# Gated linear attention: one pair product and one mask a level for both directions, carried state at the second level, and near and far pairs copied by ScalarE

### Which function is being tuned?

```python
def gla_chunk_scan(q, k, v, g, s0):
    ...
    def step(s, blk):
        qc, kc, vc, gc = blk
        b = jnp.cumsum(gc, axis=2)
        o = jnp.einsum('bhtk,bhkv->bhtv', qc * jnp.exp(b), s)
        diff = b[:, :, :, None, :] - b[:, :, None, :, :]
        decay = jnp.exp(jnp.where(lower_tri, diff, -jnp.inf))
        att = jnp.einsum('bhtk,bhsk,bhtsk->bhts', qc, kc, decay)
        o = o + jnp.einsum('bhts,bhsv->bhtv', att, vc)
        b_end = b[:, :, -1:, :]
        s = jnp.exp(b_end[:, :, 0, :, None]) * s + jnp.einsum('bhsk,bhsv->bhkv', kc * jnp.exp(b_end - b), vc)
        return s, o
...
def gla_bidirectional(lat, ctx):
    ...
    oc_f, sc_f = gla_chunk_scan(qc, kc, vc, gc[0], s0)
    oc_b, sc_b = gla_chunk_scan(rev(qc), rev(kc), rev(vc), rev(gc[1]), s0)
    ol_f, _ = gla_chunk_scan(ql, kl, vl, gl[0], sc_f)
    ol_b, _ = gla_chunk_scan(rev(ql), rev(kl), rev(vl), rev(gl[1]), sc_b)
    return ol_f + rev(ol_b), oc_f + rev(oc_b)
```

### What does the change do?

Both directions of a level now share one product: one factor buffer holds the keys' factors and another the queries', for the left half from one direction and the right half from the other, so that one product has the forward pairs in one corner and the backward pairs in the other, and one mask takes both. The level 64 comes first and needs no mask (ScalarE copies its two corners); the level 128 comes last and is copied by ScalarE. The exponents of the carried state are made at the start into a buffer of their own, and its products run after the second level in two PSUM banks of their own. Gate products stand ahead of the transposes of q and k, and exp and log run by halves. The squares of the attention heads move to ScalarE. A wait of the exponents of a level for the first products of the level before is new, as are the numbers of modulation steps after each level. The diff, cut:

```diff
-MOD_GATES, MOD_START, MOD_LEVEL = 1, 2, 2
+MOD_GATES, MOD_START = 1, 2
+MOD_LEVELS = [1, 2, 2, 2, 2, 2, 2, 0]
 GLA_H, GLA_DK, GLA_DV = 4, 64, 128
 GLA_GATE_NORM = 16.0
 GATE_RANK = 16
-LEVELS = [128, 64, 32, 16, 8, 4, 2, 1]
+LEVELS = [64, 32, 16, 8, 4, 2, 1, 128]
+MASKED = [m for m in LEVELS if m < 64]
+PLAIN = [n for n, m in enumerate(LEVELS) if m >= 64]
+N_MASKS = len(MASKED) * P
...
-    masks = np.zeros((2, 7, P, P))
-    for n, m in enumerate(LEVELS[1:]):
+    masks = np.zeros((len(MASKED), P, P))
+    for n, m in enumerate(MASKED):
         blk, right = p // (2 * m), (p // m) % 2
-        fwd = (blk[:, None] == blk[None, :]) & (right[:, None] == 0) & (right[None, :] == 1)
-        masks[0, n], masks[1, n] = fwd, fwd.T
+        masks[n] = (blk[:, None] == blk[None, :]) & (right[:, None] != right[None, :])
...
+        CARRY = Banks(bank[6:8], carry_full, carry_free)
+        def pair_bank(eng, fill):
+            eng.wait_ge(pairs_full, fill + 1)
+            return bank[fill % 4]
+        def level_fill(n, s, odd):
+            return 4 + 4 * n + 2 * s + odd
...
+        X_carry = hT_flat[:, 2048:4096]
...
+                log_exp()
+                for d in range(2):
+                    part = X[1][:, 1024 * d:1024 * (d + 1)]
+                    seen.next(gate_in)
+                    nc.scalar.activation(part, part, ACT.Exp).then_inc(gate_soft, 1)
+                    seen.next(gate_soft, 1 + d)
+                    nc.scalar.activation(part, part, ACT.Ln, bias=1.0).then_inc(gate_soft, 1)
                 mod_copy(mod_rows_late, MOD_GATES)
-                seen.next(gate_in)
-                log_exp()
-                nc.scalar.activation(X[1], X[1], ACT.Exp).then_inc(gate_soft, 1)
-                seen.next(gate_soft)
-                nc.scalar.activation(X[1], X[1], ACT.Ln, bias=1.0).then_inc(gate_soft, 1)
-                mod_copy(mod_rows_late)
-                for n in range(len(LEVELS) + 1):
+                act.wait_ge(a_free, whole["z", 0])
+                for t in range(NT):
+                    nc.scalar.activation(mix[:, t, 0:640], zs[0][:, t, 1536:2176], ACT.Square).then_inc(heads_squared, 1)
+                def exponent(xl):
                     seen.next(expo_in)
-                    nc.scalar.activation(X[n % 2], X[n % 2], ACT.Exp, scale=1.0 / GLA_GATE_NORM).then_inc(expo_out, 1)
-                    if n == 0:
-                        mod_copy(mod_rows_late, MOD_START - 1)
-                    if n >= 2:
-                        mod_copy(mod_rows_late, MOD_LEVEL)
-                for d in range(2):
-                    drain((kst[:, d].rearrange("p f j k -> p (f j k)"), lambda b: b[:, :], 1.0, None))
-                for d in range(2):
-                    drain(*[(state[64 * o:64 * o + 64, d].rearrange("p f (o v) -> p f o v", o=2)[:, :, o, :],
-                             lambda b, o=o: b[64 * o:64 * o + 64, :].rearrange("p (f o v) -> p f o v", f=2, o=2)[:, :, o, :], 1.0, None)
-                            for o in range(2)])
-                act.wait_ge(a_free, whole["z", 0])
+                    nc.scalar.activation(xl, xl, ACT.Exp, scale=1.0 / GLA_GATE_NORM).then_inc(expo_out, 1)
+                def quads(v):
+                    return v.rearrange("p (j h t) -> p j h t", j=2, h=2)
+                def near_pairs():
+                    for s in range(2):
+                        for odd in range(2):
+                            b = pair_bank(act, level_fill(0, s, odd))
+                            for o in range(2):
+                                keys, queries = slice(64 * o, 64 * o + 64), slice(64 - 64 * o, 128 - 64 * o)
+                                i = nc.scalar.activation(att_same[keys, s, :, odd::2, queries], quads(b[:, :])[keys, :, :, queries], ACT.Copy)
+                            i.then_inc(pairs_free, 1)
+                def far_pairs():
+                    for s in range(2):
+                        for odd in range(2):
+                            b = pair_bank(act, level_fill(len(LEVELS) - 1, s, odd))
+                            nc.scalar.activation(att_other[:, s, :, odd::2, :], quads(b[:, :]), ACT.Copy).then_inc(pairs_free, 1)
+                def carry_keys():
+                    for d in range(2):
+                        b = CARRY.filled_bank(act)
+                        nc.scalar.activation(kst[:, d].rearrange("p f j k -> p (f j k)"), b[:, :], ACT.Copy).then_inc(carry_free, 1)
+                def carry_state():
+                    for d in range(2):
+                        b = CARRY.filled_bank(act)
+                        for o in range(2):
+                            i = nc.scalar.activation(
+                                state[64 * o:64 * o + 64, d].rearrange("p f (o v) -> p f o v", o=2)[:, :, o, :],
+                                b[64 * o:64 * o + 64, :].rearrange("p (f o v) -> p f o v", f=2, o=2)[:, :, o, :], ACT.Copy)
+                        i.then_inc(carry_free, 1)
+                exponent(X[0])
+                mod_copy(mod_rows_late, 1)
+                exponent(X[1])
+                exponent(X_carry)
+                near_pairs()
+                mod_copy(mod_rows_late, MOD_START - 1)
+                exponent(X[0])
+                carry_keys()
+                mod_copy(mod_rows_late, MOD_LEVELS[0])
+                carry_state()
+                mod_copy(mod_rows_late, MOD_LEVELS[1])
+                for n in range(3, len(LEVELS)):
+                    exponent(X[n % 2])
+                    mod_copy(mod_rows_late, MOD_LEVELS[n - 1])
+                far_pairs()
...
-                for col in (0, 256):
-                    head_features(lambda t, f: z[:, t, col + f * P:col + (f + 1) * P], 2, NT)
-                A.drained(pe)
                 seen.next(mod_ready)
                 gw = sm("gate_w", "p (d n) -> p d n", d=2)
-                for d in range(2):
-                    if d == 1:
-                        mod_late(MOD_GATES)
+                def gate_products(d):
                     for f in range(2):
                         b = V.take(pe)
                         nc.tensor.matmul(b[:, :], gw[:, d, f * P:(f + 1) * P], lrT, start=True,
                                          stop=True).then_inc(v_full, 1)
+                gate_products(0)
+                for col in (0, 256):
+                    head_features(lambda t, f: z[:, t, col + f * P:col + (f + 1) * P], 2, NT)
+                gate_products(1)
+                mod_late(MOD_GATES)
+                A.drained(pe)
                 def pair_products(blocks):
@@ -1608,53 +1669,59 @@
                     pair_products([(lambda f: kT[:, f, :], lambda f: qT[:, f, :], sl, sl) for sl in at])
                 mod_late(MOD_START)
                 tile = [slice(0, P), slice(P, S)]
-                for n, m in enumerate(LEVELS):
+                def level(n):
                     seen.next(level_ready)
-                    xl = X[n % 2].rearrange("p (d f s t) -> p d f s t", d=2, f=2, s=2)
-                    def src(d, s):
-                        return lambda f: xl[:, d, f, s, :]
-                    if m == P:
-                        for s in range(2):
-                            pair_products([(src(d, s), src(d, s), tile[d], tile[1 - d]) for d in range(2)])
-                        continue
+                    if n in PLAIN or n - 1 in PLAIN:
+                        G.drained(pe)
+                    xl = X[n % 2].rearrange("p (w f s t) -> p w f s t", w=2, f=2, s=2)
+                    far = LEVELS[n] == P
+                    for s in range(2):
+                        pair_products([(lambda f: xl[:, 0, f, s, :], lambda f: xl[:, 1, f, s, :], tile[j], tile[1 - j if far else j])
+                                       for j in range(2)])
+                xi = X_carry.rearrange("p (w f t) -> p w f t", w=4, f=2)
+                def carried():
+                    seen.next(level_ready)
                     for d in range(2):
-                        for s in range(2):
-                            pair_products([(src(d, s), src(d, s), tile[j], tile[j]) for j in range(2)])
-                            if s == 1:
-                                mod_late(1)
+                        b = CARRY.take(pe)
+                        for f in range(2):
+                            for j in range(2):
+                                o = (f * 2 + j) * P
+                                i = nc.tensor.transpose(b[:, o:o + P], xi[:, d, f, j * P:(j + 1) * P], ident)
+                        i.then_inc(carry_full, 1)
+                    mod_late(MOD_LEVELS[1] - 1)
+                    for d in range(2):
+                        b = CARRY.take(pe)
+                        for f in range(2):
+                            for j in range(2):
+                                i = nc.tensor.matmul(b[:, f * 256:(f + 1) * 256], kst[:, d, f, j, :],
+                                                     z[:, 2 + j, 512 + f * 256:512 + (f + 1) * 256], start=(j == 0), stop=(j == 1))
```

(148 more changed lines are left out.)

### What does the profiler show before the change?

One profiled execution on the slowest core, in us unless ns is written; L12 is line 12 of the kernel. 1 busy time (PEld: TensorE's weight loads), 2 busy tenths in 40 slices (PEclk: granted clock), 3 DMA queues, 4 the chain that ended last, 5 costly groups with the idle time before them and its releaser, 6 DMA issues.

```text
span 1885.1 us, 23138 instructions
## 1 busy us (share of the span) xinstructions
PE 1671.5 (89%) x9028; PEld 1284.3 (68%) x9028; DVE 1143.6 (61%) x1802; ACT 1031.0 (55%) x1847; POOL 156.4 (8%) x157
## 2 busy tenths in 40 slices
PE   5998788988799994789899999978999889999988
PEld 2775546775577773667687777856878657777766
DVE  1223995444588886685489997436854465355453
ACT  4223224635388884566577775526655546446572
POOL 0000010001200002110004332000010010000000
PEclk9999888999899997899999999997999999999998
DMA  8345689011799997210478774531045314414511
GB/s 329 134 158 198 242 300 360 1 43 48 301 402 420 420 417 280 70 42 1 157 290 305 289 278 150 183 122 58 1 169 197 113 46 168 174 71 169 181 65 45
DMA packets 54427, 348.61 MB, mean 185 GB/s; under 512 B 5680, under 2 KB 5680, under 8 KB 18480
## 3 DMA queue, kind: packets, MB, share of 16 engines
q1 hardware_dynamic: 48128, 323.68, 45.7%
q0 software_dynamic: 6192, 23.46, 3.2%
HBM read 317.75 MB, written 29.36 MB: 184 GB/s over the span
## 4 chain that ended last, share of the span: by engine, by line
PE 65%; DVE 16%; ACT 10%; DMA 5%; issue 3%; POOL 1%; SPq 0%; POOLq 0%; DVEq 0%; ACTq 0%
PE bank L1343 15%; PE bank L1345 14%; PE bank L1344 14%; DMA ring_float<-weights_dram 3%; DVE ring_float32r L2820 2%; PE bank L1376 2%; ACT ring_high L706 2%; DVE Z_float32r L2820 2%; DVE ring_float32r L2317 2%; PE bank L1573 1%; ACT hT_float L754 1%; PE bank L1601 1%; PE bank L1562 1%; PE bank L1719 1%; PE bank L1775 1%
## 5 line engine op out<-in xcount | busy, mean ns | idle before, releaser
L2317 DVE TENSOR_TENSOR ring_float32r<-ring_float,ring_high 128x1024 fp32r<-128x1024 f32 x206 | 245.5, 1227 | 310.7 <-ACT ring_high L706 310.3
L706 ACT ACTIVATE ring_high<-ring_float 128x1024 fp32r<-128x1024 f32 x206 | 209.4, 1061 | 273.5 <-DMA ring_float<-weights_dram 271.6
L1343 PE MATMUL bank<-ring_high,x_float32r 128*128 128x512 f32 x608 | 242.0, 398 | 7.3 <-DVE mix_float32r L2356 4.3
L1344 PE MATMUL bank<-ring_float32r,x_float32r 128*128 128x512 f32 x608 | 238.7, 393 | 0.0
L1345 PE MATMUL bank<-ring_high,mix_float32r 128*128 128x512 f32 x576 | 226.4, 393 | 0.0
L2820 DVE TENSOR_TENSOR ring_float32r<-ring_float,ring_high 128x1024 fp32r<-128x1024 f32 x122 | 154.5, 1312 | 30.0 <-ACT ring_high L861 29.9
L1343 PE MATMUL bank<-ring_high,arena_float32r 128*128 128x512 f32 (+1 forms) x404 | 155.7, 385 | 18.8 <-DVE arena_float32r L2346 6.1
L2820 DVE TENSOR_TENSOR Z_float32r<-Z_float,arena_float32r 128x1024 fp32r<-128x1024 f32 x126 | 163.0, 1338 | 13.2 <-ACT arena_float32r L861 12.9
L1345 PE MATMUL bank<-ring_high,arena_float32r 128*128 128x512 f32 (+1 forms) x404 | 153.0, 379 | 0.0
L1344 PE MATMUL bank<-ring_float32r,arena_float32r 128*128 128x512 f32 (+1 forms) x404 | 152.7, 378 | 0.0
L1343 PEld LDWEIGHTS bank<-ring_high,x_float32r 128*128 128x128 f32 x608 | 114.1, 188 | 41.2 <-issue 6.6
(11 more groups left out here) (415 smaller groups left out, 3245.1 us busy)
## 6 DMA issues: line engine op xcount, KB each, us to landing
ring_float<-weights_dram SPq DMA_DIRECT2D x216, 1024.0 KB, 4.9
Z_float<-weights_dram SPq DMA_DIRECT2D x63, 1024.0 KB, 7.1
sent<-post_row SPq DMA_DIRECT2D x1, 11776.0 KB, 38.2
Z_float<-sent SPq DMA_DIRECT2D x23, 512.0 KB, 9.1
made<-mix_float POOLq DMA_DIRECT2D x21, 512.0 KB, 7.9
post_row<-norm_post_dram POOLq DMA_DIRECT2D x4, 512.0 KB, 4.8
small<-small_dram SPq DMA_DIRECT2D x1, 1072.0 KB, 9.4
x_float<-x_dram SPq DMA_DIRECT2D x1, 1024.0 KB, 5.6
```

Source lines behind the costliest of these rows:

```text
L706: nc.scalar.activation(ring_high[:, slot, half], ring[:, slot, half], ACT.Copy).then_inc(high_ready, 1)
L1343: nc.tensor.matmul(out, left[0], right[0], start=start, stop=False)
L1344: nc.tensor.matmul(out, left[0], right[1], start=False, stop=False)
L2317: ve.tensor_tensor(ring_low[:, slot, half], ring[:, slot, half], ring_high[:, slot, half], ALU.subtract).then_inc(low_ready, 1)
```

### How fast was the old version?

| | |
|---|---|
| median of 3 runs | 1886.58 us (1885.7 to 1891.57) |
| profiled execution | 1886.94 us, span 1885.1 us |
| PE busy | 1671.5 us (89%) |
| DVE busy | 1143.6 us (61%) |
| ACT busy | 1031.0 us (55%) |
| mean granted clock | 0.951 |
| 210 to 280 us, 70 us long | PE 59.9, DVE 68.1, ACT 15.6, DMA share 0.65 to 0.98 |
| 290 to 300 us, 10 us long | PE 4.39, DVE 5.31, ACT 1.20 |

### Faster or slower?

The kernel now needs 1.3% less time.

The changed kernel took 1863.41 us (median of 4 runs, 1861.61 to 1866.97) against 1886.89 us before (median of 4 runs, 1885.7 to 1891.57): a ratio of 0.9873, interval 0.9851 to 0.9896, or 23.5 us less. The profiled execution, the slowest of the four, took 1866.97 us.

What follows compares the result with a forecast made beforehand. It took VectorE to bound the levels before (97% busy, 210 to 280 us), with VectorE and weight loads close afterwards. Terms of 10 (loop), 7 (gates) and 14 us (carried state) summed to 31 us less: 1856 us, range 1844 to 1873.

Steps and rivals of the forecast that it cites:

- Gates: Ahead of the level loop: gate products first and exp and log by halves bring the first level's products from 195.4 to about 188 us, 7 us.
- Level loop: In the levels: VectorE loses 26.5 us of work, but 23 loads must still arrive, so the loop gets 10 us shorter, not 26.
- 2.6 us a load: Weight stream in the levels: each load takes about 2.6 us with the queue always full, so 23 loads cost about 60 us.
- a loop of 77 us: Level loop of roughly 90 us before: about 77 us after, allowing for waits of VectorE and the loads on one another.
- VectorE keeps about 69 us: In the level loop: VectorE's remaining work is about 69 us, close to the loads' about 60 us.
- Carried state: Behind the levels: it holds the path from 290.3 to 304.3 us; moved to the second level, those 14 us go.
- The way to slower: In the levels: new exponent wait and ScalarE's modulation-row copies make serial loops of about 15 us, about 1895 us; slower 0.04.
- Passing to the end: From the levels to the kernel's end: the whole 31 us lies ahead of a chain through PE in attention and reaches the end.

### Why was the prediction right?

The prediction was faster, 1856 us with a range of 1844 to 1873; measured were 1863.41 us. The direction, the place and the way to the end were right; the gain was 23.5 us where 31 were summed, and two of the three terms were too large. In the profiled executions, 20.0 us apart, the parts are: start of the levels 6.7 us (forecast 7), level loop 5.7 us (forecast 10), carried state 7.7 us (forecast 14).

**The main cause of the gain** is that both directions of a level share one product and one masked copy. With nearly the number of products and masked copies of the kernel before put back (48 of its 56 masked copies), and all else of the change kept, the kernel took 1877.7 us, 14.7 us more (give or take 5; its profiled execution shows 8.3 us in this place). With only the masked copies put back it took 1871.8 us, 7.4 us more (give or take 7). The kernel before was limited in the levels by VectorE (78.06 of 80 us busy from 200 to 280 us), and this took the work from it. The second cause is the earlier gates: with their order put back alone the kernel took 1876.3 us, 11.3 us more (give or take 6). The two uncertainties overlap, so the times alone do not rank them. They add up to slightly more than the whole 23.5 us, within their uncertainty. One rival was left untested: the copies and squares that went from VectorE to ScalarE, about 11 us of VectorE's work. With products and masked copies doubled, the levels and the carried state together are still 5.1 us shorter than in the kernel before (105.6 against 110.7 us); this work or the early factors of the carried state can be behind that.

- *Gates, forecast 7 us.* Shown, and in place: the first level's products came at 188.75 us instead of 195.44 us. Undone inside the changed kernel it cost 11.3 us: in the trace 8.8 us up to the first level and 2.8 us behind it. A modulation step just ahead of the levels waits 13.7 us for ScalarE there; that this wait is what makes it more than 6.7 us was not tested alone.
- *Level loop, forecast 10 us of a possible 26, because the weight stream would take over.* The mechanism is shown, and the size was too large. With the bytes of the modulation loads halved, the kernel before did not move (1887.9 against 1888.4 us), and the changed kernel got 8.5 us faster (1854.6 us). So the change moved the limit of the levels from VectorE to the stream, which holds back about 8.5 us. That is not all of the 26 us of VectorE time: of the 24 us that VectorE now waits ahead of its masked copies, 11.75 us pass while TensorE makes the carried state in the second level, and 8.4 us in the levels behind it, where TensorE waits for loads. VectorE itself is close behind as a limit, since 17 us more of masked copies cost 7.4 us (give or take 7).

  The mis-sized number is the stream's pace. I took 2.6 us a load and a loop of 77 us. The 2.6 us are the time at a queue that is always full. The measured pace is one load used every 3.0 us, as before: a level with four loads took 10 to 13 us, 60 us for the 20 loads from 222.3 to 282.3 us, at a DMA share of 0.84 from 223 to 283 us. At 3.0 us the 23 loads counted cost 69 us and not 60. The likely reason is that the three slots come free only when TensorE has used them; no run had more slots.

  The loop without the carried state, read from the kernel that had its products moved behind the seventh level, was 89.2 us (99.4 less 10.1), against 94.9 us before (195.44 to 290.35): 5.7 us, not 10. My 77 us was also set against "roughly 90", and a difference of 13 was then entered as 10, while "VectorE keeps about 69 us" fits only a loop of 95 us. The baseline had not been read off the rows: against the true 94.9 us, a loop of 77 us is a gain of 18 us. That the term entered was as near as 10 us is luck.
- *Carried state, forecast 14 us.* This step failed in size. "Moved to the second level those 14 us go" supposed that TensorE and the stream had room for it there. They had not: the second level took 20.9 us with it and 12.0 us without, so it costs 9.0 us, against 10.1 us at the end. With its products put back behind the seventh level the kernel took 1868.0 us, 7.2 us more with an uncertainty as large; the traces say 2 us. The carried state's part did shrink by 7.7 us, from 15.8 us between the last masked copy and the output products (290.35 to 306.13 us) to 8.1 us (the 97.3 us of the changed kernel less 89.2 us for its loop without it). More likely than the place, the early factors did it. Before, TensorE stood still for 4.6 us while VectorE worked on an attention head (2.1 us) and then made the factors (2.5 us), and the key by value products behind that took 5.9 us at a granted clock of 0.62, where they take 3.7 us at 1.00 in the changed kernel (before, then changed kernel):

```profile
297.55:303.46 5.91, 5.89 (x16) 4.45 (x16) 0.00 (x0) 0.76 (x2) 0.00 (x0) 0.62 1.02 421
208.90:212.70 3.80, 3.76 (x20) 2.96 (x16) 2.88 (x5) 0.76 (x3) 0.71 (x2) 1.00 0.93 328
```

  That part was read from traces only; no run had it alone.
- *The way to slower, that each level becomes a serial loop.* It did not come. I also misread the new wait: it counts 4 + 4(n-1) fills, which is the last product of the level before the previous one, so it only guards the factor buffer about to be overwritten. It does not tie the exponents to the previous level, as the prediction and the description of the change said. ScalarE's copies did hold the modulation steps (5.3 us at 190.8 us, between the first and the second level), once and not in each level.
- *Passing to the end.* Right: 20.1 us at the output products, 20.0 us in the span of the profiled executions.

The Trainium skill, "Perfetto Trace Analysis", section "Optimization Strategy", says that a kernel can have regimes in which the most-contended engine changes. This trace agrees, and shows it after a change too: from 200 to 280 us VectorE was at 98% before, and afterwards no engine is above 83%, with loads holding 46.5% of the chain of waits from 223 to 283 us. Its section "Identifying the Most-Contended Engine" would have picked VectorE rightly before. After, occupancy alone (TensorE 66.0 us, DMA share 0.80) names nothing as clearly as the run with halved loads does.

### What carries over to other kernels?

Relief of a saturated engine is worth only what lies between it and the next limit, so work out the next limit's time from its measured pace under this buffering, not from its peak. Test for it by halving its load in both kernels: the same edit that changes nothing before and 8.5 us after shows where the limit went. Work moved into a loop is free only if the engine that does it idles there, and a chain of waits that names an engine before the change (21 us of loads here) does not prove that it sets the pace.

### What did the runs show of the hardware?

TensorE's granted clock took part of what the smaller work gave. One level's 32 pair products took 2.06 us where the clock was granted in full and 3.79 us at half, in the same kernel, as the windows view of the changed kernel shows for a late level and for an early one:

```profile
270.00:273.70 3.70, 3.70 (x36) 3.49 (x32) 1.34 (x2) 2.40 (x2) 0.00 (x0) 0.50 0.99 387
222.40:224.30 1.90, 1.90 (x33) 1.78 (x33) 0.73 (x2) 0.00 (x0) 0.00 (x0) 1.00 0.48 203
```

The lower level (1.2 GHz of 2.4) came in levels where TensorE had waited for loads, though not behind every such wait: the products at 232.16 us, just behind a wait of 4.8 us, took 2.06 us. In the 80 us from 200 us the mean was 0.88 before, 0.84 in the changed kernel, and 0.93 with the loads halved, where six of eight levels' products took 2.06 us. So the 8.5 us of that run are the loads' pace and the clock together, and no run here parts them. The Trainium skill, "TensorE: Matmul & The Clock Gate", section "Part 1: The HAM clock gate", names the two levels and says that waits on DMA can make the clock fall; the trace agrees in the order of events.

The load stream itself reached 427 GB/s in the fullest slice of 2.55 us in the levels and still averaged 322 GB/s from 223 to 283 us. The Trainium skill, "DMA: Bandwidth & Descriptors", section "Where 436 GB/s comes from", gives 435 GB/s as the ceiling of the fabric and about 358 GB/s as what binds a load from HBM; the trace agrees with the first and is above the second.
